# The recurrence's gate products taken as three products of split operands

**Profile.** How to read it: one execution, slowest core, us unless ns; L and a number is a source line. 1 busy time by engine, 2 the same in 40 slices (tenths; PEclk the granted TensorE clock), 3 DMA queues, 4 the chain that set the end, 5 groups by cost and what they waited for, 6 DMA issues and landing times.

```text
span 2399.7 us, 39589 instructions
## 1 busy us (share of the span) xinstructions
PE 2236.5 (93%) x15677; PEld 2070.4 (86%) x15677; DVE 1232.9 (51%) x1431; ACT 904.1 (38%) x1067; POOL 953.6 (40%) x945
## 2 busy tenths in 40 slices
PE   6998999999998999990799999999999999999995
PEld 6898677778787888870799999999999999999994
DVE  6321363635346555547455555555555555556564
ACT  4211535343433222211244444444444444445443
POOL 1000696836004444423524443234422444326343
PEclk9999999999998999985799999999999999999997
DMA  8753677779686455534366776667765677668893
GB/s 255 228 163 136 221 255 257 262 274 318 212 275 202 145 177 177 176 111 134 119 177 197 210 212 194 178 197 207 212 196 179 197 204 212 198 180 284 252 294 118
DMA packets 361347, 491.58 MB, mean 205 GB/s; under 512 B 26183, under 2 KB 283293, under 8 KB 360240
## 3 DMA queue, kind: packets, MB, share of 16 engines
q1 hardware_dynamic: 326544, 410.63, 52.7%
q0 software_dynamic: 14736, 49.81, 8.7%
q10 hardware_dynamic: 19984, 30.05, 3.7%
HBM read 388.26 MB, written 102.19 MB: 204 GB/s over the span
## 4 chain that ended last, share of the span: by engine, by line
PE 44%; DMA 2%; issue 2%; POOL 2%; ACT 1%; DVE 1%; ACTq 0%; POOLq 0%
PE p_U L72 7%; PE p_G L72 7%; PE p_G L74 7%; PE p_G L73 7%; PE p_U L73 7%; PE p_U L74 7%; PE p_Y L2051 2%; PE p_X L2041 1%; DMA p_xf<-s_acc 1%; PE p_X L2027 1%; DMA s_acc<-p_ys,p_idx 0%; ACT p_w_hi L1779 0%; DMA out<-p_prow,p_oidx 0%; POOL p_prow L2137 0%; POOL s_acc L2180 0%
## 5 line engine op out<-in xcount | busy, mean ns | idle before, releaser
L1859 DVE TENSOR_TENSOR p_w_lo<-p_raw,p_w_hi 128x2048 fp32r<-128x2048 f32 x189 | 433.6, 2294 | 243.3 <-ACT p_w_hi L1779 243.3
L1779 ACT CAST p_w_hi<-p_raw 128x2048 fp32r<-128x2048 f32 x189 | 360.5, 1907 | 0.0
L72 PE MATMUL p_G<-p_x_hi,p_w_hi 128*128 128x258 f32 x1024 | 292.1, 285 | 1.4 <-DVE p_x_lo L1863 1.4
L72 PE MATMUL p_U<-p_x_hi,p_w_hi 128*128 128x258 f32 x1024 | 291.3, 284 | 0.0
L74 PE MATMUL p_G<-p_x_hi,p_w_lo 128*128 128x258 f32 x1024 | 289.8, 283 | 0.0
L73 PE MATMUL p_G<-p_x_lo,p_w_hi 128*128 128x258 f32 x1024 | 289.4, 283 | 0.0
L2111 POOL TENSOR_SCALAR p_hot<-lane,q_t 86x96 bf16<-86x96 f32 x360 | 288.8, 818 | 0.0
L74 PE MATMUL p_U<-p_x_hi,p_w_lo 128*128 128x258 f32 x1024 | 288.7, 282 | 0.0
L73 PE MATMUL p_U<-p_x_lo,p_w_hi 128*128 128x258 f32 x1024 | 288.6, 282 | 0.0
L2180 POOL DMA_INDIRECT s_acc<-p_ys,p_idx x45 | 75.4, 1675 | 471.1 <-DVE p_ys L1932 461.3
L72 PE MATMUL p_ps<-p_w_hi,p_t_hi 128*128 128x512 f32 x544 | 227.6, 418 | 15.9 <-DMA p_t_lo<-s_ht 13.9
(11 more groups left out here) (321 smaller groups left out, 5270.9 us busy)
## 6 DMA issues: line engine op xcount, KB each, us to landing
p_raw<-in_w_gate SPq DMA_DIRECT2D x64, 1024.0 KB, 5.1
p_raw<-in_w_up SPq DMA_DIRECT2D x64, 1024.0 KB, 5.2
p_raw<-in_w_down SPq DMA_DIRECT2D x64, 1024.0 KB, 6.9
p_t_hi<-s_ht SPq DMA_DIRECT2D x68, 512.0 KB, 4.4
p_t_lo<-s_ht SPq DMA_DIRECT2D x68, 512.0 KB, 6.0
s_ht<-p_t_hi SPq DMA_DIRECT2D x17, 512.0 KB, 6.0
s_ht<-p_t_lo SPq DMA_DIRECT2D x17, 512.0 KB, 6.9
s_zq<-p_zs SPq DMA_DIRECT2D x34, 256.0 KB, 6.0
```

The costliest lines, as they stand in the source:

```text
L72: pe.matmul(out, a_hi, b_hi, start=start, stop=False)
L1779: act.copy(w_hi[i % 3][:], raw[:, i % 4]).then_inc(s["w_hi"], 1)
L1859: dve.tensor_tensor(w_lo[i % 3][:], raw[:, i % 4], f(w_hi[i % 3][:]), ALU.subtract).then_inc(s["w_lo"], 1)
```

**Starting point.**

- time, median of 3: 2402.1 us (2400.37 to 2405.46)
- the profiled execution: 2401.56 us, span 2399.7 us
- TensorE busy: 2236.5 us (93%), mean granted clock 0.959
- VectorE, ScalarE, GpSimd busy: 1232.9, 904.1, 953.6 us
- u's last pass ends, parts 0 to 3: 249.65, 370.57, 489.70, 616.87 us
- the first gate product starts, parts 0 to 3: 249.71, 370.62, 491.23, 622.54 us
- TensorE after its wait of 2.32 us ended at 333.71: products of 512 columns start 0.43 us apart until 336.87, 0.23 us apart after
- third stage: TensorE waits for y, until 740.77: 7.79 us
- the w_out splits on VectorE: 732.66 to 737.29 (4), 740.63 to 747.42 (4)

**Reference program.**

```python
def _block_diag(u, w, b):                      # w: 8 blocks of 64x64, (2 directions) x (r, i)
    ub = u.reshape(bsz, t, LRU_BLOCKS, LRU_BLOCK)
    return jnp.einsum('btnc,ncd->btnd', ub, w).reshape(bsz, t, LRU_WIDTH) + b

def _rg_lru(u, w_r, b_r, w_i, b_i, lam, reverse):
    r = jax.nn.sigmoid(_block_diag(u, w_r, b_r))
    i = jax.nn.sigmoid(_block_diag(u, w_i, b_i))
    log_a = -LRU_C * r * jax.nn.softplus(-lam)
    gated_x = jnp.sqrt(-jnp.expm1(2.0 * log_a)) * (i * u)
    _, h = lax.associative_scan(_linear_scan_op, (jnp.exp(log_a), gated_x), axis=1, reverse=reverse)
    return h

def _recurrent_group(xb, gate, conv_w, conv_b, ...):
    u = _centred_depthwise_conv(xb, conv_w, conv_b)
    h_fwd = _rg_lru(u, ..., False)
    h_bwd = _rg_lru(u, ..., True)
    return _rmsnorm((h_fwd + h_bwd) * jax.nn.gelu(gate), out_g)
```

**Patch.**

- The gate weights of a part lie in one tensor `wg`; ScalarE copies it to float32r (`wg_hi`) and VectorE makes the rest (`wg_lo`). ScalarE copies u to `u_hi`, VectorE makes `u_lo = u - u_hi`, both in slot 2 after u's last pass. Each gate piece is then three float32r products and waits for all four.
- `u_hi` lies in the memory of `xb`, `u_lo` in that of `gate`, so the gate rows are loaded in slots 6 to 9 instead of 2 to 5, and the gelu goes from slot 10 to 11 and writes to `m[0]`.
- The identity's load, a block of its own with a wait before the first stage, becomes the first transfer inside that stage; TensorE waits for it before its first transpose.
- In the first step of the third stage all eight w_out splits stand after the squares (ScalarE) and after the sums and the gating (VectorE).
- Two state buffers move into another tensor, and a few semaphores are merged.

```diff
@@ recurrence, TensorE
                 def gates(j, d, x, first):
                     if d == 0 and x == 0:
-                        wait(pe, s["u4"], j + 1)
-                        wait(pe, s["wld"], 128 * j)
+                        wait(pe, s["uhi"], 2 * j + 2)
+                        wait(pe, s["ulo"], 2 * j + 2)
...
-                        pe.matmul(G[g % 3][:, 0:width], w[d][x][:], u[:, at_:at_ + width], start=True, stop=True).then_inc(s["gmm"], 1)
+                        three(pe, G[g % 3][:, 0:width], wg_hi[:, 2 * d + x, :], wg_lo[:, 2 * d + x, :],
+                              u_hi[:, at_:at_ + width], u_lo[:, at_:at_ + width], True, True).then_inc(s["gmm"], 1)
@@ recurrence, ScalarE slot
+                    if n == 2:
+                        wait(act, s["wld"], 128 * j)
+                        wait(act, s["gmm"], NG_ * j)
+                        act.copy(wg_hi[:], wg[:]).then_inc(s["uhi"], 1)
+                        wait(act, s["u4"], j + 1)
+                        act.copy(u_hi[:, PAD:TP], u[:, PAD:TP]).then_inc(s["uhi"], 1)
...
-                    if n == 10:
+                    if n == 11:
                         wait(act, s["g_ld"], 64 * j + 64)
-                        act.activation(gate[:, PAD:TP], gate[:, PAD:TP], ACT.Gelu_apprx_tanh).then_inc(s["gl"], 1)
+                        for name in DIRS:
+                            wait(act, s[name, "b"], j + 1)
+                        act.activation(m[0][:, PAD:TP], gate[:, PAD:TP], ACT.Gelu_apprx_tanh).then_inc(s["gl"], 1)
@@ recurrence, VectorE slot
+                    if n == 2:
+                        wait(dve, s["uhi"], 2 * j + 1)
+                        dve.tensor_tensor(wg_lo[:], wg[:], f(wg_hi[:]), ALU.subtract).then_inc(s["ulo"], 1)
+                        wait(dve, s["uhi"], 2 * j + 2)
+                        wait(dve, s["gl"], j)
+                        dve.tensor_tensor(u_lo[:, PAD:TP], u[:, PAD:TP], xb[:, PAD:TP], ALU.subtract).then_inc(s["ulo"], 1)
@@ recurrence, transfers
-                    if 2 <= n < 6:
-                        load_row(gate, LT + j, n - 2, s["g_ld"])
+                    if 6 <= n < 10:
+                        if n == 6:
+                            wait(sp, s["gmm"], NG_ * j + NG_)
+                        load_row(gate, LT + j, n - 6, s["g_ld"])
@@ third stage, ScalarE step (VectorE alike: behind the sums and the gating)
                         gate(it, c)
-                        if opening:
-                            for k in range(4):
-                                weight(k)
                         squares(it, c)
                         if opening:
-                            for k in range(4, KC):
+                            for k in range(KC):
                                 weight(k)
@@ start
-        with nc.Block() as block:
-
-            @block.sync
-            def _(sp):
-                sp.dma_start(ident[:], io["c_ident"]).then_inc(id_ld, 16)
-                sp.wait_ge(id_ld, 16)
...
+                sp.dma_start(ident[:], io["c_ident"]).then_inc(id_ld, 16)
                 sp.dma_start(g1[:], io["norm1_g"].partition_broadcast(P)).then_inc(g_ld, 16)
...
+                pe.wait_ge(id_ld, 16)
                 for t in range(3):
                     turn(t)
```

More of the change, by code:

```diff
@@ L87, in banks, with project_first @@
         return [self.ctx.enter_context(self.nc.psum_tensor(f"{name}{i}", [P, 512], F32)) for i in range(n)]
-def project_first(nc, sem, io, dr, ident, down, channels, front, turned_, w0_ld):
+def project_first(nc, sem, io, dr, ident, down, channels, front, turned_, w0_ld, id_ld):
     RUNS = [(0, 3), (3, 7), (7, 11), (11, 14), (14, 17)]
@@ L131, in project_first @@
         w_ld = [sem(f"p1_w_ld{i}") for i in range(4)]
-        w, par, lam = channels
+        wg, par, lam = channels
+        w = [[wg[:, 2 * d + x, :] for x in range(2)] for d in range(2)]
         w0, par_ld = sem("p1_w0"), sem("p1_par_ld")
@@ L216, in _ @@
                 pool.wait_ge(cst, 1)
-                for row in w:
-                    for t in row:
-                        pool.memset(t[:], 0.0).then_inc(w0, 1)
+                pool.memset(wg[:], 0.0).then_inc(w0, 1)
                 for t in range(NT):
@@ L272, in slot @@
                             act.dma_start(down[:], io["c_down"]).then_inc(par_ld, 16)
-                            act.wait_ge(w0, 4)
+                            act.wait_ge(w0, 1)
                         with nc.allow_non_contiguous_dma(reason="small parameters, channels on partitions"):
@@ L290, in _ @@
                 act.wait_ge(par_ld, 16 * (CONV + 9))
-                act.wait_ge(w0, 4 + 128)
+                act.wait_ge(w0, 1 + 128)
             @block.vector
@@ L423, in heads_and_recurrence @@
         zs = [mem.sb(f"p2_zs{b}", [P, HALF]) for b in range(R)]
-        xb, gate, u = mem.sb("p2_xb", [P, TP + 1]), mem.sb("p2_gate", [P, TP]), mem.sb("p2_u", [P, TP])
+        u_hi, u_lo, u = mem.sb("p2_xb", [P, TP + 1], F32R), mem.sb("p2_gate", [P, TP], F32R), mem.sb("p2_u", [P, TP])
+        xb, gate = f(u_hi[:]), f(u_lo[:])
+        wg_hi, wg_lo = (mem.sb(f"p2_wg_{x}", [P, 4, P], F32R) for x in ("hi", "lo"))
         r, i_, a = ([mem.sb(f"p2_{x}{d}", [P, TP]) for d in range(2)] for x in "ria")
@@ L430, in heads_and_recurrence @@
         rope, k_rot, k_tmp = [mem.sb(f"p2_rope{b}", [P, 192]) for b in range(4)], [turned_[:, b * HALF:(b + 1) * HALF] for b in range(3)], mem.sb("p2_k_tmp", [P, HALF])
-        vb, state = [vg_a[:, b * HALF:(b + 1) * HALF] for b in range(2)], [state_a] + [mem.sb(f"p2_state{b}", [P, HALF]) for b in range(1, 4)]
+        vb, state = [vg_a[:, b * HALF:(b + 1) * HALF] for b in range(2)], [state_a[:], mem.sb("p2_state1", [P, HALF])[:]] + [turned_[:, b * HALF:(b + 1) * HALF] for b in (4, 5)]
         faded, q_rot = mem.sb("p2_faded", [P, HALF]), [turned_[:, b * HALF:(b + 1) * HALF] for b in range(3, 6)]
-        w, par, lam = channels
+        wg, par, lam = channels
+        w = [[wg[:, 2 * d + x, :] for x in range(2)] for d in range(2)]
         CB, OG, S4, NS4, HB = CONV, CONV + 1, CONV + 2, CONV + 4, CONV + 6
@@ L441, in heads_and_recurrence @@
         Z, G, S, B = ps[0:3], ps[3:6], ps[6], ps[7]
-        names = ("w_ld w_hi w_lo pmm ev cur cst ab ex w1 ln soft l1p mx spt s4 ns4 hb x_ld g_ld u1 u2 u3 u4 gl y1 y2 "
-                 "ysq yhi ylo ssm st sinit sadd smean wld gmm th k1 k2 k3 vb fd bmm up piece").split()
+        names = ("w_ld w_hi w_lo pmm ev cur cst ab ex w1 ln soft l1p mx spt hb x_ld g_ld u1 u2 u3 u4 gl y1 y2 "
+                 "ysq yhi ylo ssm st sinit sadd smean wld gmm th uhi ulo k1 k2 k3 vb fd bmm up piece").split()
         s = {x: sem(f"p2_{x}") for x in names}
@@ L545, in store_state @@
                     wait(sp, s["up"], n + 1)
-                    sp.dma_start(dr["back"][tile(n)], state[(n + 1) % 4][:]).then_inc(b_st[(n + 1) % 4], 16)
+                    sp.dma_start(dr["back"][tile(n)], state[(n + 1) % 4]).then_inc(b_st[(n + 1) % 4], 16)
                 def slot(j, n, first, last):
@@ L572, in slot @@
                         if n == 0:
-                            sp.dma_start(dr["back"][NT], state[0][:]).then_inc(b_st[0], 16)
+                            sp.dma_start(dr["back"][NT], state[0]).then_inc(b_st[0], 16)
                         if n >= 4:
@@ L603, in _ @@
                     wait(sp, z_first[b], 16 * len(range(b, 2 * LT * 5, 4)))
-                sp.wait_ge(s["cst"], 6)
+                sp.wait_ge(s["cst"], 7)
                 for q in range(4):
@@ L627, in _ @@
                 pool.memset(u[:, 0:PAD], 0.0).then_inc(s["cst"], 1)
-                pool.memset(state[0][:], 0.0).then_inc(s["cst"], 1)
+                pool.memset(gate[:, 0:PAD], 0.0).then_inc(s["cst"], 1)
+                pool.memset(state[0], 0.0).then_inc(s["cst"], 1)
                 pool.memset(ss[:], 0.0).then_inc(s["sinit"], 1)
@@ L653, in scanned @@
                     wait(pool, s["up"], n)
-                    wait(pool, s["cst"], 6)
-                    pool.tensor_tensor(heads(faded[:]), heads(state[n % 4][:]), down[:, 2 * H:3 * H].unsqueeze(2).broadcast_to([P, H, P]), ALU.mult).then_inc(s["fd"], 1)
+                    wait(pool, s["cst"], 7)
+                    pool.tensor_tensor(heads(faded[:]), heads(state[n % 4]), down[:, 2 * H:3 * H].unsqueeze(2).broadcast_to([P, H, P]), ALU.mult).then_inc(s["fd"], 1)
                 for j in (K_, Q_):
@@ L665, in _ @@
                 pool.wait_ge(s["smean"], 1)
-                pool.wait_ge(s["cst"], 6)
+                pool.wait_ge(s["cst"], 7)
                 pool.tensor_tensor(rstd_lru[:], part[:], nh[:], ALU.pow).then_inc(s["smean"], 1)
@@ L848, in update @@
                     wait(dve, b_st[(n + 1) % 4], 16 * ((n + 1) // 4))
-                    dve.tensor_tensor(state[(n + 1) % 4][:], faded[:], B[:], ALU.add).then_inc(s["up"], 1)
+                    if n in (1, 2):
+                        wait(dve, q_st[n], 16 * users[n])
```

(15 more changed lines are left out.)

**Effect.** The kernel needs nearly the same time, 0.31% more.

| | before | after |
|---|---|---|
| time, median | 2399.89 us (2396.11 to 2405.46, 12 runs) | 2406.95 us (2403.69 to 2411.59, 12 runs) |
| ratio, 95% interval | | 1.0031 [1.0023, 1.0039] |
| profiled execution, its span | 2399.7 us | 2402.5 us |
| TensorE busy | 2236.5 us | 2231.5 us |
| VectorE, ScalarE busy | 1232.9, 904.1 us | 1249.0, 913.3 us |

The kernel is slower by 0.31%. TensorE is busy 5 us less and the kernel still ends later.

The account below looks back on a forecast made before the run. The prediction took TensorE to set the second stage's time. Its terms, -10 for products, +12.3 for waits, +6 for clock and -2.2 for the start, summed to +6, a little taken off: 2406 us, 8 times in 10 within 2398 to 2413.

Parts of the forecast that it names:

- The side: Whole kernel: 2406 us; chances 0.15 faster by over 0.2%, 0.43 within 0.2%, 0.42 slower by over 0.2%.
- The products: Second stage's gates: three products per piece save 0.85 us a set, in 12 of 16 sets, about 10 us.
- the sets that were to wait for ScalarE's tanhs: Third set of each part, 4 of 16: waits for ScalarE, then busy with the decay, so not counted as gaining.
- The exposed chain: Behind u's last pass: copy, subtraction and hand-overs, about 4.6 us; exposed in parts 0 and 1, 12.3 us in all.
- the premise that only u could make TensorE late: Second stage: TensorE sets the time, products back to back, and only u can make it late at the gates.
- The clock: Behind each of three new waits TensorE's clock is lower for a few microseconds: 1.5 to 2.5 us each, about 6 us.
- The start: First stage's first transfer goes out about 2.2 us sooner, no longer behind the identity's load, and all shifts with it.
- The moved w_out splits: Third stage: the wait for y shortens, but the splits' own low parts are then awaited: nothing gained.

**Why the prediction was right.**

The change makes the gate products of the recurrence cheaper and places the making of their operands between the convolution u and TensorE. The main cause of the measured outcome is that chain: with its copies and subtractions left out, and the three products fed from data that lay ready, the kernel took 2389.4 us, against 2406.95 us with it. With plain float32 products that merely had to wait for the splits it took 2413.5 us, against 2399.7 us without the splits. So the splits cost 14 to 18 us and the cheaper products give back 6.5 to 10.2 us.

- **The side.** A small loss was forecast, 2406 us within 2398 to 2413, and 2406.95 us was measured. The chances named left the side nearly open: 0.42 for slower by over 0.2%, 0.43 for within 0.2%. Measured is 0.31% [0.23, 0.39]. The forecast lies 3.9 us above the median of three runs known then, 2402.1 us; by 12 runs that median is 2399.89 and the loss 7.1 us. The terms below summed to 6.
- **The products.** Foretold: 0.85 us a set, in 12 of 16 sets, 10 us. Measured without the splits: 10.2 us. The total held, but both factors were off. A set starts about 8.6 us after the one ahead, before 9.15: 0.54 us each, not 0.85. With the projection's 24 products of 5.45 us taken off, a set cost 3.7 us and costs 3.1, where 3.76 and 2.9 were foretold: the new products of 128 columns take 0.29 us in all, not 0.2, and four pieces of 512 columns 2.83 us, not 2.7. And the sets that were to wait for ScalarE's tanhs gain as well: where such waits show, a set loses some 0.2 to 0.3 us to them. Sixteen times 0.54 is 8.6 us. The Trainium skill, FP8 and Floating Point Precision, TensorE Precision Notes, says that a true float32 product makes four passes through the array. Here a float32 product of 512 columns is two records 0.43 us apart, 0.86 us in all, and float32r products start 0.23 us apart. That is 3.7 of them for one float32 product, so the trace comes near to four against three.
- **The exposed chain.** Foretold: 4.6 us behind u, bare in parts 0 and 1, 3.1 us in part 2, hidden in part 3, 12.3 us in all. In the trace the chain takes 5.1 us in parts 0 and 1 (in part 1 copy 1.91, subtraction 2.98, hand-overs 0.2). The waits ahead of the gates are 6.43, 5.26 and 1.61 us, and none in part 3, where the subtraction ends 0.4 us before TensorE arrives. Before, TensorE already waited 1.26 us for u in part 0. Against the trace of the kernel with three products and no splits, the first set starts 5.3 us later in part 0, loses 4.5 us more on the way into part 1 and 2.2 us more on the way into part 2: 12.0 us. So the size was right. Part 2 was priced too dear: u is ready 2.8 us before TensorE arrives there, not 1.5, as TensorE waits 2.0 us for the low parts of the projection's weights on the way, and the chain takes 4.4 us, so 1.6 us show. That also answers the premise that only u could make TensorE late.
- **The clock.** Foretold: three waits, 1.5 to 2.5 us lost behind each, 6 us, by what followed a wait of 2.32 us in the kernel before. Measured: 2.8 us in part 1, where products were 0.43 us apart instead of 0.23. In part 2 the wait of 1.61 us brought no drop. In part 0 the set behind the wait takes 10.40 us to the next, 1.8 more than a later one, at the lower clock. But nothing was added there on balance: it took 10.57 us in the kernel before, which waited 1.05 us for ScalarE inside the set at the full clock, and 10.62 us without the splits, where a wait of 1.96 us for u brought the lower clock too. This term was sized at twice what it is.
- **The start.** Foretold: 2.2 us, all of it passed on to the end. The first stage's first transfer of its own went out at 1.20 us instead of 2.97, so 1.77 us sooner, and the second stage began 1.77 us earlier; u was ready 1.5 us earlier in part 0. With plain float32 products and no splits but all the rest of the change, the whole kernel stayed at 0.9994 [0.9985, 1.0004] of before. In the trace of that kernel the early start is gone in part 0, where u's input came only 0.24 us earlier. So a gain in the end is neither shown nor excluded.
- **The moved w_out splits.** Foretold: the wait for y gets shorter and the low parts are awaited instead, nothing gained. Measured: 7.79 us became 3.35 us for y and 3.52 us for the low parts, 0.9 us less. These are the two waits and the work between them:

```profile
742.15 4.62 DVE L1427 TENSOR_TENSOR w_out_lo<-p_raw,w_out_hi 128x1024 fp32r<-128x1024 f32 x4
```

```profile
742.29 1.11 PE L1138 MATMUL p_ps<-ident,p_y 128*128 128x128 f32 x4 [3.35 <-DVE p_y L1394]
...
746.92 0.77 PE L72 MATMUL p_ps<-w_out_hi,p_yl_hi 128*128 128x512 f32 x1 [3.52 <-DVE w_out_lo L1427]
```

The four splits take 4.62 us, start only when y is done, and TensorE has just its transposes to do meanwhile.

That the predicted and measured times lie 1 us apart is partly luck. A clock term too large by about 3 us stands against a start gain of 2.2 us that the times don't show. The sum of +6 was rounded down to a loss of 3.9 us, where 7.1 were measured, and the median of three runs that it was added to was 2.2 us too high.

**What to carry to other kernels.**

Before making a product cheaper through prepared operands, read how long its input has been ready when the product starts: in the kernel before 0.05 us in parts 0 and 1, which lost 4.5 to 5.3 us each ahead of the gates, 1.5 us in part 2, which lost 1.6 to 2.2, and 5.7 us in part 3, which lost nothing. The gain was 0.54 us a set, four sets a part, and the preparation 4.4 to 5.1 us a part, on two engines in turn and behind the last pass of a full-length tensor. By these numbers it would pay only where other products stand ahead in TensorE's order to cover it; a kernel with the gates a slot later, or with the preparation cut in pieces, was not run. To price such a change, run the cheap form on data that lie ready and the dear form behind the new wait: the two together say which half decides.

**What the runs showed of the hardware.**

A subtraction of two SBUF operands on VectorE grows long beside GpSimd's work. The same one of 512 columns, the low part of the gate weights, took 1.75 us in part 1, where GpSimd does its rotations, and 0.68 us in part 3, where no GpSimd instruction ran beside it; that of u took 2.98 and 2.30 us.

```profile
627.54 0.68 DVE L892 TENSOR_TENSOR p_wg_lo<-p_wg,p_wg_hi 128x512 fp32r<-128x512 f32 x1
628.15 2.30 DVE L895 TENSOR_TENSOR p_gate<-p_u,p_xb 128x2064 fp32r<-128x2064 f32 x1
```

The ends of the instructions line up. In part 1 GpSimd's product ended at 373.44 us and the short subtraction at 373.98; the next one ended at 375.11 and the subtraction of u at 377.27. In parts 0, 1 and 2 the short subtraction ended 0.54 us after the GpSimd instruction that was running when it began, and in parts 0 and 1 that of u ended 2.16 us after. GpSimd is slowed as well: its products of 512 columns took 3.13 us beside VectorE's pass and 1.28 us at 378.57 us, when VectorE was done.

The Trainium skill, SBUF — State Buffer, section "SBUF: two separate sides", says that VectorE with two SBUF inputs and GpSimd take turns at one shared pair of ports, each holding it for a whole instruction. The ends agree with that, though no run here took GpSimd's work away. By these rows it put about 0.7 us on the chain in each of parts 0 and 1.

What a wait costs in clock depends on where the stretch at the lower clock falls. In part 0 the granted clock was 0.50 from 250.2 to 257.0 us, and TensorE still waited until 253.30, so 3.7 us of its work ran slow and the set took 10.40 us to the next. In part 1 it was 0.50 from 376.5 to 383.3 us, nearly all of it behind the wait, which ended at 377.38; 5.9 us of work ran slow and the set took 11.40 us. The longer wait of 6.43 us thus cost less than that of 5.26 us. Behind 1.61 us in part 2 the clock stayed at 1.00.
